# Convolution feed-forwards: 512-column products of the upper weight parts with both parts of x, halves added later

### What is the reference?

```python
def conv_ffn(h, w_up, conv_w, conv_b, w_down):   # w_up 1024 x 5632, w_down 2816 x 1024
    n = h.shape[1]
    u = h @ w_up
    half = CONV_W // 2
    u_pad = jnp.pad(u, ((0, 0), (half, half), (0, 0)))
    c = conv_b + u_pad[:, 0:n] * conv_w[0]
    for j in range(1, CONV_W):
        c = c + u_pad[:, j:j + n] * conv_w[j]
    gate, val = jnp.split(c, 2, axis=-1)
    return (jax.nn.silu(gate) * val) @ w_down
```

### What was edited?

From the third step on the convolution feed-forwards, too, use `up_in_halves`, with the copy of one half by ScalarE and the add of the other by VectorE. The copies go to another place of `wk`, since the convolution holds its taps in the old one.

```diff
@@ def ffn(norm, then, w_up, w_down, scale, conv_layer)
-            l0 = number("lower", 2 * (FF_STEPS - FF_LAG)) if conv_layer is None else 0
+            l0 = number("lower", 2 * (FF_STEPS - FF_LAG))
@@ TensorE
                 def up(j):
-                    if st["conv"] is None and j >= FF_LAG:
+                    if j >= FF_LAG:
                         up_in_halves(j)
                         return
@@ ScalarE, lower
-                eng.activation(wk[:, 2 + part, :].rearrange("p (n c) -> p n c", c=SEQ), halves_of(st, part, 1), ACT.Copy).then_inc(S["ffn_lower"], 1)
+                eng.activation(wk[:, 6 + part, :].rearrange("p (n c) -> p n c", c=SEQ), halves_of(st, part, 1), ACT.Copy).then_inc(S["ffn_lower"], 1)
@@ ScalarE, ffn
-                    halves = st["conv"] is None and j >= FF_LAG
+                    halves = j >= FF_LAG
                     if halves:
                         lower(st, j, 0)
@@ VectorE, ffn
-                        step(eng.tensor_tensor(both, halves_of(st, part, 0), wk[:, 2 + part, :].rearrange("p (n c) -> p n c", c=SEQ), ALU.add))
+                        step(eng.tensor_tensor(both, halves_of(st, part, 0), wk[:, 6 + part, :].rearrange("p (n c) -> p n c", c=SEQ), ALU.add))
                         hold()
                         return eng.tensor_tensor(both, both, norms, ALU.mult)
 
-                    halves = st["conv"] is None and j >= FF_LAG
+                    halves = j >= FF_LAG
                     if halves:
                         added(0).then_inc(S["gate_scaled"], 1)
                     else:
```

### What did one profiled run look like?

How to read it: one execution, slowest core, us unless ns; L and a number is a source line. 1 busy time by engine, 2 the same in 40 slices (tenths; PEclk the granted TensorE clock), 3 DMA queues, 4 the chain that set the end, 5 groups by cost and what they waited for, 6 DMA issues and landing times.

```text
span 2228.9 us, 38355 instructions
## 1 busy us (share of the span) xinstructions
PE 2160.8 (97%) x16306; PEld 2029.0 (91%) x16306; DVE 1556.7 (70%) x2288; ACT 1138.6 (51%) x1407; POOL 326.1 (15%) x276
## 2 busy tenths in 40 slices
PE   8998999999999999999999999999999999899998
PEld 7787999998799999999988899999999998899997
DVE  5676888844778787677856757767777566756775
ACT  5446644536565454445746555345435455555443
POOL 2630000054000000000645020000000015320000
PEclk9999999999999999999999999999999999999999
DMA  9663455543345555556643545555555653454552
GB/s 288 175 170 124 152 189 180 190 152 133 114 137 189 203 175 170 189 173 192 196 137 104 183 153 170 189 185 175 189 190 185 169 168 105 150 179 154 179 196 98
DMA packets 317597, 376.04 MB, mean 169 GB/s; under 512 B 27384, under 2 KB 283140, under 8 KB 316276
## 3 DMA queue, kind: packets, MB, share of 16 engines
q1 hardware_dynamic: 312275, 355.93, 50.0%
q0 software_dynamic: 3424, 11.50, 1.9%
q10 hardware_dynamic: 1728, 6.17, 0.8%
HBM read 364.39 MB, written 9.18 MB: 168 GB/s over the span
## 4 chain that ended last, share of the span: by engine, by line
PE 85%; DVE 8%; ACT 3%; issue 2%; DMA 1%; SPq 1%; DVEq 0%; ACTq 0%
PE banks L904 18%; PE banks L905 17%; PE banks L907 17%; PE banks L1383 12%; PE banks L1384 6%; PE banks L945 3%; PE banks L946 3%; PE banks L949 3%; DVE wlo L1995 2%; PE banks L1192 1%; DMA raw<-in_ev_w_in 1%; PE banks L1230 1%; PE banks L1216 1%; ACT whi L1487 1%; SPq L782 1%
## 5 line engine op out<-in xcount | busy, mean ns | idle before, releaser
L1995 DVE TENSOR_TENSOR wlo<-raw,whi 128x2048 fp32r<-128x2048 f32 (+2 forms) x296 | 668.5, 2261 | 229.7 <-ACT whi L1487 229.3
L904 PE MATMUL banks<-x_parts,wlo 128*128 128x256 f32 x3192 | 810.3, 285 | 14.1 <-DVE gt L2031 7.1
L905 PE MATMUL banks<-x_parts,whi 128*128 128x256 f32 x3192 | 803.7, 283 | 0.0
L1487 ACT ACTIVATE whi<-raw 128x2048 fp32r<-128x2048 f32 (+3 forms) x340 | 632.9, 1874 | 198.1 <-PE banks L907 153.6
L904 PEld LDWEIGHTS banks<-x_parts,wlo 128*128 128x128 f32 x3192 | 613.2, 192 | 30.1 <-issue 20.7
L905 PEld LDWEIGHTS banks<-x_parts,whi 128*128 128x128 f32 x3192 | 613.8, 192 | 0.0
L907 PE MATMUL banks<-x_parts,whi 128*128 128x256 f32 x3192 | 520.1, 283 | 0.0
L907 PEld LDWEIGHTS banks<-x_parts,whi 128*128 128x128 f32 x3192 | 443.9, 192 | 0.0
L1383 PE MATMUL banks<-x_parts,whi 128*128 128x512 f32 x1152 | 408.7, 399 | 0.0
L872 POOL TENSOR_TENSOR wlo<-raw,whi 128x512 fp32r<-128x512 f32 x168 | 221.7, 1353 | 1094.5 <-ACT whi L1487 1094.5
L1384 PE MATMUL banks<-x_parts,wlo 128*128 128x256 f32 x1152 | 323.7, 281 | 0.0
(11 more groups left out here) (276 smaller groups left out, 2295.3 us busy)
## 6 DMA issues: line engine op xcount, KB each, us to landing
raw<-in_ffn_w_gu SPq DMA_DIRECT2D x88, 1024.0 KB, 5.1
raw<-in_ffn_w_down SPq DMA_DIRECT2D x66, 1024.0 KB, 4.9
raw<-in_ffn_w_up SPq DMA_DIRECT2D x44, 1024.0 KB, 5.2
raw<-in_w_in SPq DMA_DIRECT2D x38, 1024.0 KB, 5.3
raw<-in_ca_w_kv SPq DMA_DIRECT2D x16, 1024.0 KB, 5.4
raw<-in_od_w_in SPq DMA_DIRECT2D x12, 1024.0 KB, 5.2
raw<-in_ev_w_in SPq DMA_DIRECT2D x10, 1024.0 KB, 8.5
raw<-in_ca_w_q SPq DMA_DIRECT2D x8, 1024.0 KB, 5.3
```

Of the source, the lines that this page charges most:

```text
L904: eng.matmul(out, a[1], b[0], start=first and i == 0, stop=False, skip_group_check=True)
L905: eng.matmul(out, a[0], b[1], start=False, stop=False, skip_group_check=True)
L1487: eng.activation(whi[s % SETS][:, 0:ch["n"]], raw[i % SLOTS][:, 0:ch["n"]], ACT.Copy).then_inc(S["weights_hi"], 1)
L1995: eng.tensor_tensor(wlo[s][:, 0:n], full[:, 0:n], whi[s][:, 0:n].bitcast(F32), ALU.subtract).then_inc(S["weights_split"], 1)
```

### How fast was the old version?

| | |
|---|---|
| median of 3 runs | 2235.57 us (2235.37 to 2235.7) |
| the profiled execution | 2231.05 us, span 2228.9 us |
| TensorE busy | 2160.8 us, 97% of the span |
| VectorE, ScalarE, GpSimd busy | 1556.7, 1138.6, 326.1 us |
| granted TensorE clock, mean | 0.994 |
| first convolution feed-forward, 251 to 445 us | TensorE busy 193.73, VectorE 160.66, ScalarE 102.94 of 194 us, GpSimd 0 |

### What did the forecast say?

TensorE bounds the convolution feed-forwards until the change makes VectorE the limit; 2.2 us at the start and 2.5 at the end give about 4.7 per feed-forward, 9.4 for two: 2245.0 us, 8 times in 10 between 2238.0 and 2250.5.

### Did it help?

Run time stayed within half a per cent, up by 0.48%.

The change makes the kernel slower: 2245.74 us against 2234.75 us (medians of 12 runs each, taken together), a ratio of 1.0048 with a 95% interval of 1.0035 to 1.0061, that is 10.7 us (7.8 to 13.6). The profiled execution took 2245.94 us, span 2244.2 us, TensorE clock 0.993.

What follows compares the result with a forecast made beforehand.

Steps and rivals of the forecast that it cites:

- The forecast that TensorE gains 0.21 us a step: Convolution feed-forwards' up products: 32 k-tiles take 11.31 us, not 11.52; 18 steps change, 3.8 us in all.
- The forecast that VectorE becomes the limit, at 17.28 us a step: Convolution feed-forwards: VectorE's free step of 15.84 us gains 1.44 us, exceeding TensorE's new 17.07; the 3.8 us stay unseen.
- The start of the stage: 2.2 us forecast: Low part of the next value weights, fourth step: 2.9 us later, stalling TensorE about 2.6 us, 2.2 net.
- The end of the stage: 2.5 us forecast: Last down product waits for VectorE's activation, about 14 us after the last up product, against 11.52 before: 2.5 us more.
- The sum: 9.4 us, 4.7 in each of two stages: Loss at start and end of each convolution feed-forward together: about 4.7 us each, 9.4 us for two.
- The time forecast, 2245.0 us: Whole kernel after the change: 2245.0 us, 8 times in 10 between 2238.0 and 2250.5; slower 0.79.
- The rival: bank pairs without a spare: Experiments' rival, no chance given: bank pairs and ScalarE's copy hold TensorE back; without the multiply, stage 186 us or more.

### Why was the prediction nearly right, and what its sum left out?

**The main cause.** The form in halves makes VectorE add two bank halves and then multiply by the norm's scale, where it had one scaled read. That is two more operations of 0.69 us in each step of the convolution feed-forwards from the third on, and VectorE had no room for them. With the change but without the multiply, the two stages took 182.1 us each, against 187.4 and 188.2 us with it and 181.8 us in the kernel before. The kernel before with a copy and a multiply in place of its scaled read, and nothing else of the change, took 187.2 us a stage and 2246.5 us in all. So VectorE's extra operations alone account for 5.4 us a stage, nearly all of the 5.6 us by which the second stage grew.

**The forecast that TensorE gains 0.21 us a step.** Right in size: with the multiply left out, in steps in which TensorE never paused, a step's up products (32 k-tiles) start over 11.31 us and no longer 11.52. None of it arrived in the changed kernel. Only with the multiply left out and ScalarE's rounding moved ahead did a stage become shorter than before, by 0.85 us of the 1.9 us that nine steps save; about 0.9 us went to waits at two places near the start, where the weights had come just in time before (0.3 us of waits there already), and 0.4 us to the pause before the last down products.

**The forecast that VectorE becomes the limit, at 17.28 us a step.** Right: its splits came 17.29 to 17.43 us apart after, where its free step before was 15.84 us, and none of its reads of gate and value banks waited for TensorE. The profile's 70% of the span for VectorE hides this. What shows it is one step in the timeline of this stage, with VectorE's waits for its partner engines counted as part of its step: 2.15 us of it is a wait for ScalarE's tap.

**The start of the stage: 2.2 us forecast.** The forecast was that VectorE, late from the start, would end the low part of the fifth step's value weights 2.9 us later, and that TensorE would wait 2.6 us for it, 2.2 us net of what its shorter products save. VectorE did come 2.9 us later (54.66 against 51.73 us after the stage's first scaled read). TensorE began those products at 54.7 us, against 52.3 us before: 2.4 us, as it had needed them 0.2 us earlier than the forecast took it to. So the sum was nearly right and the picture wrong, that TensorE never pauses in the kernel before and would pause once. The products' starts in the first stage show three waits of 1.1 to 1.3 us: for the gate weights of the fourth step, the down weights of the second, and the value weights of the fifth. The first two had no margin in the kernel before (TensorE paused 0.1 to 0.2 us at each), which the prediction didn't look at. They leave the sum as it is, since the last wait ends when VectorE is ready, whatever TensorE waited before.

**The end of the stage: 2.5 us forecast.** The last activation was to come about 14 us after the last up product, against 11.52 us of down products before it. Right: it ended 14.1 us after, and TensorE waited 2.6 us for it.

**The sum: 9.4 us, 4.7 in each of two stages.** The timed loss is 10.7 us (7.8 to 13.6). In the traces the two stages grew by 11.9 us, the second by 5.6. By TensorE's starts in the second stage these are 2.4 us at the start, 0.2 us over the steps between, 2.7 us at the pause at the end with its restart, and 0.25 us that the sum left out: the stage ends with VectorE and not with TensorE. Before, TensorE began its last down products 1.08 us after VectorE had begun the last activation, after the change 0.83 us; the residual adds follow the activation by the same 2.81 us, so the stage slips 0.25 us further than TensorE's products. The time forecast, 2245.0 us, came closer to the 2245.74 us measured than its sum by luck: it started from a median of 3 runs that lies 0.8 us above that of 12. In the first stage of the profiled execution the granted clock fell besides, behind the pause at the end: there the first residual add came 3.47 us after the activation, which makes 0.7 of the 0.8 us by which this stage is longer than the second.

**The rival: bank pairs without a spare (each is filled in every step) and ScalarE's copy ahead of the add.** With the multiply left out they cost 0.3 us a stage together (182.1 us against 181.8). That was a balance: TensorE's shorter products gave back what ScalarE's order took. The copy waits for TensorE's gate products, and the rounding of the down weights waits behind it; this held VectorE up to 1.1 us a step once it had room, and TensorE 1.4 us at the end. In the changed kernel itself the order cost at most 0.2 us a stage: with the rounding moved ahead the stages still took 187.2 us and the whole 2246.0 us. No kernel that has the form in halves here and computes the whole result came out faster than the kernel before; giving the down weights' low parts to GpSimd made it much slower (2345.6 us).

### What carries over to other kernels?

A form that was good in one stage isn't good in another with the same products: compare there the free step of the second-slowest engine, its waits for helpers included, with the new step of the slowest. Here 1.23 us of room (TensorE's new step of 17.07 us less VectorE's 15.84) met 1.44 us of new work, and the gain of 0.21 us a step turned into a loss of 5.6 us a stage, nearly all of it at the two ends, where TensorE needs what VectorE has only just made. Before work is given to an idle engine, look up when its input is made and when its output is needed: GpSimd was idle, but in a step of the kernel that gave it the down weights' low parts it had 2.9 us, from the end of ScalarE's rounding (343.2) to TensorE's last value product (346.1), for work that took it 7.5.

### What was not expected of the hardware?

The granted clock fell once after TensorE's pause, and once not. After the 2.58 us pause in the first stage of the changed kernel the products of 256 columns started 0.21 us apart for 3.4 us, and no longer 0.12, which is the lower of the clock's two levels (1.2 GHz, not 2.4); after the same pause in the second stage they didn't. The table of windows after has both (window; busy us and instructions of PE, PEld, DVE, ACT, POOL; granted clock, DMA share, GB/s):

```profile
436.00:440.00 4.00, 4.00 (x23) 4.00 (x22) 3.42 (x3) 0.93 (x2) 0.00 (x0) 0.57 0.60 195
840.00:844.00 4.00, 3.96 (x33) 3.99 (x34) 4.00 (x3) 1.26 (x3) 0.00 (x0) 1.00 0.63 196
```

In the changed kernel with the down weights' low parts made by GpSimd the granted clock was 0.50 over 4 us behind each of six pauses of 4.40 us. In the first stages of the kernel before with two operations for each read and of the changed kernel with the rounding ahead it stayed at 1.00 behind pauses of 2.4 and 2.5 us.

VectorE and GpSimd slow each other, and not in every operation. This is seen in one step of the changed kernel with the down weights' low parts made by GpSimd. While GpSimd worked from 343.20 to 350.69, VectorE's operations with two inputs in SBUF took longer (the split 2.94 against 2.28 us, the multiply 1.03 against 0.69), and the add with one input in a bank did not (0.68):

```profile
344.96 2.94 DVE L1996 TENSOR_TENSOR wlo<-raw,whi 128x2048 fp32r<-128x2048 f32 x1 [2.19 <-ACT whi L1488]
347.82 0.68 DVE L2620 TENSOR_TENSOR wk<-banks,wk 128x512 f32<-128x512 f32 x1
348.53 1.03 DVE L2622 TENSOR_TENSOR wk<-wk,norm_scale 128x512 f32<-128x512 f32 x1
```

The Trainium skill, "SBUF — State Buffer", section "SBUF: two separate sides", says that VectorE and GpSimd share a pair of ports, which one of them holds for a whole instruction, when the VectorE operation runs in a two-port mode, or has two SBUF inputs while the GpSimd operation reads SBUF. The trace agrees in which of these three operations grew. Two inputs are not the whole of it here: in the kernel before with the same move a cast with one input in SBUF grew as well while GpSimd worked, from 0.43 to 1.41 us, and no row shows in which mode it ran:

```profile
327.53 1.41 DVE L2667 CAST x_parts<-wk 128x512 fp32r<-128x512 f32 x1
```

GpSimd's four pieces took 7.49 us in the step above. In the kernel before with the same move they took 5.07 us in a step in which VectorE did one operation beside them, with one input in a bank, and up to 7.51 us in others.
